# Mixer stage: input weights in 512-column groups, packed block weights, key/value units in halves, first input unit ahead of the state-space unit

## The edit

The input projection keeps the state-space unit and a unit of keys and values of the compressed blocks at 256 columns; the other columns are laid out in three groups of 496, 512 and 512 columns, each group held in two units (the upper and the lower half of the contraction), and each token half goes through both. There are 8 input units a layer where there were 9. The first unit is now the 256-column token unit, done half by half between the transposes of the normed rows; the state-space unit follows. The block weights are split as all others are; a 128 x 30 stationary tile holds the high and low parts of 15 blocks, multiplied by 256-column weights in fp32r, with one more 15-column matmul against the low weights, and the two 15-row results are added by the transposing matmul (`K_FOLD`). Key/value units are issued as two halves with small work between, the order of small work on all engines is rearranged, and the state-space output tiles are split earlier into a tile of their own.

```diff
-IN_UNITS = [[(I_S5, I_END)], [(I_CQ, I_CKV)], [(I_CKV, I_NQ)], [(I_NQ, I_KC)], [(I_KC, I_KW)],
-            [(I_KW, I_FQ), (I_FF, I_S5)], [(I_FQ, I_FK)], [(I_FK, I_FV)], [(I_FV, I_FF)]]
-N_IN = len(IN_UNITS)
+IN_GROUPS = [[(I_KC, I_KW)], [(I_CQ, I_NQ), (I_KW, I_FQ), (I_FF, I_S5)], [(I_NQ, I_KC), (I_FQ, I_FK)],
+             [(I_FK, I_FV), (I_FV, I_FF)]]
+N_IN = 2 * len(IN_GROUPS)
...
-                rows_transposed(1)
-                s, n, ns = mid(0)
-                unit_feature(s, n, ns, bank(0), FI_MIX)
-                row_scale(1)
-                token_unit(1)
+                def group_half(g, t, half):
+                    s, _, ns = mid(l, 2 * g + half)
+                    w = sum(b - a_ for a_, b in IN_GROUPS[g])
+                    if half == 0 and 2 * g + t > 2:
+                        pe.wait_ge(*E.at("proj_done", 2 * g + t))
+                    pe.wait_ge(*E.at(split_done[s], ns + 1))
+                    for k in range(KT // 2):
+                        c_ = slice(k * 2 * UC, k * 2 * UC + w)
+                        i = three([(x_tile(half * KT // 2 + k, t), (w_hi[s][:, c_], w_lo[s][:, c_]))], bank(t)[:, 0:w],
+                                  half == 0 and k == 0, half == 1 and k == KT // 2 - 1)
...
+                keep_clock(7, 2)
+                rows_of(1, 0, range(6))
+                first_rows_half(0, range(KT // 2))
+                rows_of(1, 0, (6, 7))
+                first_rows_half(0, range(KT // 2, KT)).then_inc(sem["proj_half"], 1)
+                rows_of(1, 1, range(6))
+                first_rows_half(1, range(KT // 2))
+                rows_of(1, 1, (6, 7))
+                s, _, _ = mid(l, 0)
+                first_rows_half(1, range(KT // 2, KT)).then_inc(sem[unit_done[s]], 1)
...
-                def phi_unit(m):
-                    s, n, _ = mid(m)
-                    q = m - M_PHI
-                    pe.wait_ge(*E.at(raw_in[s], 16 * (n + 1)))
-                    for k in range(CMP_KT):
-                        i = mm(bank(0)[0:NC_CMP, q * P:(q + 1) * P], bl[:, q // 2, k], raw[s][:, k * P:(k + 1) * P],
-                               k == 0, k == CMP_KT - 1)
+                def phi_unit(m):
+                    s, _, ns = mid(l, m)
+                    q = m - M_PHI
+                    j, half = q // 2, q % 2
+                    pe.wait_ge(*E.at(split_done[s], ns + 1))
+                    o = bank(0)[:, j * UC:(j + 1) * UC]
+                    for k in range(KT):
+                        b_ = blocks[j][:, half * KT + k]
+                        wh, wl = (w[s][:, k * UC:(k + 1) * UC] for w in (w_hi, w_lo))
+                        first, last = half == 0 and k == 0, half == 1 and k == KT - 1
+                        if first:
+                            mm(o[0:2 * NC_CMP], b_, wh, True, False)
+                        mm(o[0:NC_CMP], b_[:, 0:NC_CMP], wl, False, False)
+                        if not first:
+                            i = mm(o[0:2 * NC_CMP], b_, wh, False, last)
...
+                def kv_half(q, part):
+                    s, n, ns = mid(l, KV_UNITS[q])
+                    o = bank(KV_BANK[q])
+                    pe.wait_ge(*E.at(split_done[s], ns + 1))
...
                 probs_transposed(2)
-                times_values(2)
...
-                def mla_and_fox_transposed():
+                def two_groups_and_values():
                     pe.wait_ge(*E.at("grp_xn", 1))
-                    pe.wait_ge(*E.at("att_out", 4))
+                    pe.wait_ge(*E.at("att_tc_dve", 4))
                     mixer_transposed(MO_ORDER[2:4])
                     mixer_transposed(MO_ORDER[4:6])
+                    times_values(2)
```

More of the change, by code:

```diff
@@ L39 @@
 I_FQ, I_FK, I_FV, I_FF, I_S5, I_END = 1004, 1260, 1516, 1772, 1776, 2032
-IN_UNITS = [[(I_S5, I_END)], [(I_CQ, I_CKV)], [(I_CKV, I_NQ)], [(I_NQ, I_KC)], [(I_KC, I_KW)],
-            [(I_KW, I_FQ), (I_FF, I_S5)], [(I_FQ, I_FK)], [(I_FK, I_FV)], [(I_FV, I_FF)]]
-N_IN = len(IN_UNITS)
[L44 to L49, removed]
+IN_GROUPS = [[(I_KC, I_KW)], [(I_CQ, I_NQ), (I_KW, I_FQ), (I_FF, I_S5)], [(I_NQ, I_KC), (I_FQ, I_FK)],
+             [(I_FK, I_FV), (I_FV, I_FF)]]
+N_IN = 2 * len(IN_GROUPS)
+M_PHI = N_IN + 2
+KV_UNITS = [N_IN, N_IN + 1, *range(M_PHI + 4, M_PHI + 10)]
+KV_BANK = [1, 1, 1, 3, 0, 1, 0, 1]
+M_OUT = M_PHI + 10
 M_Q = M_OUT + 4
@@ L53, with slot_of @@
 SLOTS = 3
-PHI_M = list(range(M_PHI, M_PHI + 4))
 N_UNITS = 2 * 3 * FU + N_MID
-assert N_UNITS % SLOTS == 0 and 3 * FU % SLOTS == 0
-SLOT_USES = N_UNITS // SLOTS
 FFN_AT = (0, 3 * FU + N_MID)
[L62 to L68, removed]
+def slot_of(u, l):
+    return (u + l * N_UNITS) % SLOTS, u // SLOTS
+SLOT_USES = [len(range(s, N_UNITS, SLOTS)) for s in range(SLOTS)]
 _at = 0
@@ L352, in end, with mid, ffn_unit @@
                 assert self.name not in own_steps or self.k == own_steps[self.name], (self.name, self.k)
[L355 to L365, removed]
+        def mid(l, m):
+            return *slot_of(3 * FU + m, l), slot_of(3 * FU + m, l)[1]
+        def ffn_unit(l, f, role, i=0):
+            du, i0 = dict(first=(0, 0), second=(1, 0), a=(2, 1), b=(3, 1), down=(4, 0), last=(3 * FU - 1, 0))[role]
+            s, n = slot_of(FFN_AT[f] + du, l)
+            return s, i + (n - i0), i + (n - i0)
+        FILL = [0, 16, 32, 40, 48, 56, 60]
         FI_F1, FI_MIX, FI_MEM, FI_MO, FI_XA, FI_XO, FI_F2 = range(7)
@@ L438, in ffn_loads @@
                     else:
-                        load(room(*ffn_unit(f, "first")), base)
-                        load(room(*ffn_unit(f, "second")), base + 1)
+                        load(room(*ffn_unit(l, f, "first")), base)
+                        load(room(*ffn_unit(l, f, "second")), base + 1)
                     with sp.Fori(1, FU) as i:
[L442 to L445, removed]
+                        load(room(*ffn_unit(l, f, "a", i)), base + i * 3 - 1)
+                        load(room(*ffn_unit(l, f, "b", i)), base + i * 3)
+                        load(room(*ffn_unit(l, f, "down", i - 1)), base + i * 3 + 1)
+                    load(room(*ffn_unit(l, f, "last")), base + 3 * FU - 1)
                 ffn_loads(0)
                 for m in range(N_MID):
[L449 to L453, removed]
+                    s, n, ns = mid(l, m)
+                    sp.wait_ge(*E.at(split_done[s], ns))
                     load(s, 3 * FU + m)
@@ L675, in split_mid @@
                 def split_mid(m):
-                    split(*mid(m), IN_W[m] if m < N_IN else UC)
+                    split(*mid(l, m))
                 def y_squares(q):
@@ L722, in tanh_of @@
                     else:
-                        s, n_, _ = ffn_unit(f, "second") if isinstance(i, int) and i == 0 else ffn_unit(f, "b", i)
+                        s, n_, _ = ffn_unit(l, f, "second") if isinstance(i, int) and i == 0 else ffn_unit(l, f, "b", i)
                         act.wait_ge(*E.at(unit_done[s], n_ + 1))
@@ L765, in ffn_first @@
                     else:
[L766 removed]
+                        split(*ffn_unit(l, f, "a", 1))
                         fill_hi_of(3 * f, 1, range(6))
@@ L832, in _, with evac @@
                 y_squares(0)
+                fill_hi_of(1, 0, range(6))
                 h_square(1, 0)
-                fill_hi(1)
+                fill_hi_of(1, 0, (6, 7))
+                fill_hi_of(1, 1, range(6))
+                def evac(g, t):
+                    if t == 0:
+                        act.wait_ge(*E.at("proj_half", g + 1))
+                    else:
+                        s, n, _ = mid(l, 2 * g + 1 if g else 0)
+                        act.wait_ge(*E.at(unit_done[s], n + 1))
+                    if g == 0:
+                        act.wait_ge(*E.at("rstd_done", RSTD[N_PM] + t + 1))
+                    r_, at = rstd[N_PM][:, t:t + 1], 0
+                    for lo, hi in IN_GROUPS[g]:
+                        src = bank(t if g else 4 + t)[:, at:at + hi - lo]
+                        at += hi - lo
+                        if lo == I_FF:
+                            to = flog[:, t]
+                        elif lo == I_FV:
+                            to, src = vf[:, t, :, 0:HD], v3(src, "p (h d) -> p h d", h=H)
+                        else:
+                            to = pr3[:, t, lo:hi]
+                        i = a.activation(to, src, ACT.Copy, scale=r_)
+                    i.then_inc(sem["proj_done"], 1)
@@ L835, in _ @@
+                evac(0, 0)
+                fill_hi_of(1, 1, (6, 7))
                 h_square(1, 1)
                 load_gain(1)
-                def evac(m):
-                    s, n, _ = mid(m)
[L842 to L854, removed]
@@ L983, in _ @@
                 a.activation(gates, gates, ACT.Tanh, scale=0.5).then_inc(sem["gate_th"], 1)
-                evac_kv(9)
+                act.wait_ge(*E.at("nsa_t", 1))
+                a.activation(kc2[0:HD, :], bank(6)[0:HD], ACT.Copy).then_inc(sem["nsa_kc"], 1)
```

(136 more changed lines are left out.)

488 lines of the change are left out of this document (238 added, 250 removed).

## The program it belongs to

```python
def _token_mixing(u, w_in, ...):
    proj = u @ w_in                                   # 256 x 1024 @ 1024 x 2032
    p_mla, p_nsa, p_fox, p_s5 = jnp.split(proj, ...)
    o_mla = _mla(c_q, c_kv, k_pe, ...)                # latent attention, 4 heads
    o_nsa = _nsa(q_n, kc, vc, ksl, vsl, kw, vw, g_n, ...)
    o_fox = _fox(q_f, k_f, v_f, f_f, fox_f_b)         # attention with forget gates
    o_s5 = _s5(p_s5, ...)                             # state-space scan
    y = jnp.stack([o_mla, o_nsa, o_fox, o_s5], axis=2)
    y = _rmsnorm(y, group_g).reshape(B, S, MIX_WIDTH)
    return y @ w_out

# inside _nsa: 15 overlapping blocks of 32 tokens x 64, for keys and for values
def compress(t, j):
    blocks = t[:, blk_idx] + cmp_pos[j]
    hid = jax.nn.gelu(blocks.reshape(B, n_cmp, 32 * 64) @ phi_w1[j] + phi_b1[j])
    return hid @ phi_w2[j]
```

## Where the time went without the edit

| what | before |
|---|---|
| median of 3 runs | 1339.74 us |
| the profiled execution's own time | 1336.82 us |
| its span | 1335.0 us |
| PE busy | 1300.9 us (97%), 7348 matmuls |
| DVE / ACT / POOL busy | 823.0 / 665.3 / 239.6 us |
| chain that ended last | PE 90%, issue 3%, ACT 2%, DVE 2% |
| mean granted TensorE clock | 0.991 of full speed |
| PE idle from 203 to 432 us (first layer, mixer and cross attention), by all waits listed | 6.9 us |
| PE busy / DVE busy / ACT busy from 214 to 270 us | 55.39 / 36.98 / 25.10 us |
| granted clock 214 to 270, 270 to 297, 372 to 395, 395 to 420 us | 1.00, 0.94, 0.81, 0.90 |
| HBM over the span | 168 GB/s, 132 GB/s from 214 to 270 us |

### Its profile

How to read it: one execution, slowest core, us unless ns; L and a number is a source line. 1 busy time by engine, 2 the same in 40 slices (tenths; PEclk the granted TensorE clock), 3 DMA queues, 4 the chain that set the end, 5 groups by cost and what they waited for, 6 DMA issues and landing times.

```text
span 1335.0 us, 19566 instructions
## 1 busy us (share of the span) xinstructions
PE 1300.9 (97%) x7348; PEld 1125.5 (84%) x7348; DVE 823.0 (62%) x1141; ACT 665.3 (50%) x1085; POOL 239.6 (18%) x250
## 2 busy tenths in 40 slices
PE   7999999999999999999999999999999999999998
PEld 5887888989998978888878878899899888788886
DVE  5657856765546656555576587567655665755554
ACT  6455445463336454444364555454544454644443
POOL 1728902000002010000036197010000020100000
PEclk9999999999979999999999999999999999999999
DMA  9654644225323436555555545542353343555551
GB/s 342 247 189 157 212 166 174 95 95 193 126 92 127 155 130 258 184 187 185 187 199 190 184 171 185 184 150 94 118 214 105 113 175 113 221 189 189 189 189 63
DMA packets 32734, 224.81 MB, mean 168 GB/s; under 512 B 3616, under 2 KB 4128, under 8 KB 6816
## 3 DMA queue, kind: packets, MB, share of 16 engines
q1 hardware_dynamic: 30368, 211.37, 44.5%
q10 hardware_dynamic: 2304, 12.58, 2.5%
HBM read 221.84 MB, written 2.10 MB: 168 GB/s over the span
## 4 chain that ended last, share of the span: by engine, by line
PE 90%; issue 3%; ACT 2%; DVE 2%; POOL 1%; DMA 1%; SPq 0%; ACTq 0%; DVEq 0%; POOLq 0%
PE PS L1676 86%; PE PS L1802 1%; DVE w_lo L1139 1%; DMA raw<-in_weights 1%; PE PS L1969 1%; POOL st L515 1%; ACT work L959 0%; ACT x_hi L707 0%; ACT w_hi L666 0%; DVE h L1142 0%; PE PS L2073 0%; PE PS L1751 0%; PE PS L1896 0%; PE PS L2202 0%; PE PS L1954 0%
## 5 line engine op out<-in xcount | busy, mean ns | idle before, releaser
L1139 DVE TENSOR_TENSOR w_lo<-raw,w_hi 128x1024 fp32r<-128x1024 f32 (+3 forms) x382 | 484.3, 1312 | 216.7 <-ACT w_hi L666 213.4
L666 ACT ACTIVATE w_hi<-raw 128x1024 fp32r<-128x1024 f32 (+2 forms) x372 | 369.3, 1043 | 219.8 <-PE PS L1676 200.1
L1676 PE MATMUL PS<-w_hi,x_hi 128*128 128x512 f32 (+4 forms) x1248 | 457.2, 366 | 9.3 <-DVE w_lo L1139 5.6
L1676 PE MATMUL PS<-w_lo,x_hi 128*128 128x512 f32 (+4 forms) x1248 | 446.7, 358 | 0.0
L1676 PE MATMUL PS<-w_hi,x_lo 128*128 128x512 f32 (+4 forms) x1248 | 439.4, 358 | 0.0
L1676 PEld LDWEIGHTS PS<-w_hi,x_hi 128*128 128x128 f32 x1248 | 238.4, 191 | 46.9 <-DVE w_lo L1139 6.9
L1676 PEld LDWEIGHTS PS<-w_hi,x_lo 128*128 128x128 f32 x1248 | 237.8, 191 | 35.0
L1676 PEld LDWEIGHTS PS<-w_lo,x_hi 128*128 128x128 f32 x1248 | 238.6, 191 | 32.4 <-issue 0.5
L515 POOL TENSOR_SCALAR st<-st 128x1 f32<-128x1 f32 x32 | 25.5, 796 | 633.3 <-ACT proj L689 571.2
L1676 PE MATMUL PS<-w_hi,hid_hi 128*128 128x512 f32 x320 | 124.9, 390 | 0.0
L1676 PE MATMUL PS<-w_lo,hid_hi 128*128 128x512 f32 x320 | 124.5, 389 | 0.0
(11 more groups left out here) (271 smaller groups left out, 1375.3 us busy)
## 6 DMA issues: line engine op xcount, KB each, us to landing
raw<-in_weights SPq DMA_DIRECT2D x196, 1024.0 KB, 4.8
pmat<-in_mats ACTq DMA_DIRECT2D x3, 1664.0 KB, 7.8
gain<-in_post ACTq DMA_DIRECT2D x8, 512.0 KB, 3.7
zone<-mem_scratch ACTq DMA_DIRECT2D x2, 1024.0 KB, 4.8
raw<-in_weights SPq DMA_DIRECT2D x3, 512.0 KB, 7.6
h<-in_x SPq DMA_DIRECT2D x2, 512.0 KB, 6.3
zone<-in_mem SPq DMA_DIRECT2D x1, 1024.0 KB, 10.9
mem_scratch<-zone ACTq DMA_DIRECT2D x1, 1024.0 KB, 10.6
```

Of the source, the lines that this page charges most:

```text
L666: a.activation(o[:, c_], i[:, c_], ACT.Copy).then_inc(sem[hi_done[s]], 1)
L1139: return v.tensor_tensor(o, x_, y_, op)
L1676: return t_.matmul(o, a_, b_, start=first, stop=last)
```

## On the chip

Change in run time: -0.47%.

The changed kernel took 1332.43 us (median of 19 runs, 1328.64 to 1335.73) and the kernel before 1337.89 us (median of 19 runs, 1333.61 to 1342.98). The ratio is 0.9953 with a 95% interval of 0.994 to 0.9966: faster by about half a per cent. The forecast was 1312 us, and the time lies above its range of 1301 to 1325 us.

The account below looks back on a forecast made before the run. TensorE was taken to bound the kernel where the change acts, busy 55.39 of 56 us. Per layer 6.5 + 7 + 1.5 + 1 - 2 = 14 us, 28 us for both, gave 1312 us, range 1301 to 1325 us.

Parts of the forecast that it names:

- Input columns: Input units: regrouping token columns into wider matmuls cuts 44.6 to 38.2 us a layer, saving 6.5 us on TensorE's path.
- Block weights: Four block-weight units a layer: 16 fp32r matmuls each, 14.7 us down to 7.7 us, saving 7 us.
- Start of the stage: Gap of 1.31 us ahead of the second half's transposes filled with first-half matmuls; 1 to 2 us a layer, 1.5 summed.
- Small gaps and the moved product of attention and values: Key/value halves and moved product may fill small gaps and the low-clock stretch; 1 us a layer for all.
- New waits: TensorE's new waits for splits or banks may take back about 2 us a layer.
- The way to the other side: TensorE waits at each group for VectorE's splits and the clock falls: 16 us a layer lost, about 1344 us; slower 0.04.
- The granted clock: Stretch at a granted clock of 0.81 may be filled; shares 1 us a layer with the small gaps.

## Review

### Why the prediction was right or wrong

The main cause of the outcome: of 27 us saved on TensorE in the two layers' mixers, 19 us came back as waits of TensorE for VectorE and ScalarE that the new order had created, at a handful of places in their in-order queues. TensorE's waits in a layer's mixer rose from 5.2 to 15.2 and 14.3 us. With four instructions or waits issued elsewhere, and no work removed, the waits fell to 7.1 us a layer and the kernel took 1311.1 us instead of 1332.4 us. That is 26.9 us under the kernel before, close to the 28 us that the prediction had forecast: the saving was there, and the order of the changed kernel hid it.

**Input columns: right.** The prediction took 6.5 us a layer from halving the number of matmuls at the same total of columns. The timelines give 51.39 to 44.83 us and 51.97 to 44.82 us, 6.6 and 7.2 us.

**Block weights: right.** The prediction took 7 us a layer from multiplying them in fp32r and not in fp32; measured 14.38 to 7.74 and 14.36 to 7.64 us. With the block weights back in fp32 and all else as changed the kernel took 1352.3 us, 20 us more: 13.1 us of its profile's 25.4 us more stand in the block units themselves and 11 us in other matmuls at a lower granted clock.

**Start of the stage: nearly nothing.** The prediction gave 1.5 us for filling the gap of 1.31 us. Up to the end of the row-scale transposes the stage took 11.9 us before (204.17 to 216.06). After, it took 17.4 us (203.90 to 221.32) with one more unit of 5.76 us in it, so 11.7 us: a gain of 0.2 us. The gap of 1.31 us and the wait of 0.61 us ahead of the row scale became three waits of 0.31, 0.62 and 0.46 us, because TensorE now starts on tiles whose low parts VectorE makes one at a time.

**Small gaps and the moved product of attention and values: about right.** 1 us a layer was counted for these and for a stretch at a low clock together. The wait of 1.41 us ahead of the moved product is gone from both layers; no run moves it alone.

**New waits: the step that failed.** The prediction set them at about 2 us a layer; TensorE's waits grew by 9.9 and 9.1 us. It also wrote that VectorE has room, from its busy time of 37 of 56 us. VectorE does have room: 137 of 209 us after. But a busy share does not say when an engine gets to the one instruction that TensorE wants. The four large waits of the first layer are 10.9 of its 15.2 us; three at the start of the stage are 1.4 us and four small ones 2.8 us. What stands behind each of the four:

- 2.54 us. TensorE waits for the rearranged state-space input ahead of 16 transposes that do not read it. The rearrangement is one chain: a copy and a product on VectorE, eight copies on ScalarE, eight on VectorE. It ends 6.3 us after the transposes of the row scale (221.32 to 227.60 us), and 3.7 us of small matmuls stand between; before, one input unit and these 16 transposes stood there, 7.1 us. With only this wait moved behind the transposes and the next group's first half, the kernel took 1325.3 us, and nothing came later in its place.
- 2.35 us. VectorE splits a unit and runs two scans before it takes up the variance of the latent projections, which TensorE needs first. With the variance ahead of the scans 0.72 us was left, together with the other moves.
- 3.02 us. All input units are now done before the first attention; before, the last of them, 6 us of dense work, stood between the state-space gate and the memory rows. TensorE reaches the memory rows while VectorE does the maxima of the first attention, and ScalarE has been held up by a unit's high part that nobody needs yet. With that unit behind the memory rows 2.00 us was left.
- 3.03 us. The third key/value unit goes into the slot that the second block unit leaves at about 316.8 us; 3.3 us of small matmuls and scores stand between, where a copy of 2.0 us on ScalarE and a subtraction of 2.4 us on VectorE are needed, and on both engines the third block unit's stand first. With the other two block units multiplied first this wait was gone, and 0.67 us ahead of them and 0.81 us ahead of the fourth key/value unit were left.

VectorE's timeline after (start us, duration us, instruction, count, idle before) shows the first of these. It idles for 2.30 us while ScalarE copies, and TensorE, whose row follows, waits for its last copy:

```profile
222.05 0.70 DVE L1141 TENSOR_TENSOR PS<-PS,nsa_q 128x512 f32<-128x512 f32 x1
225.05 2.40 DVE L1313 COPY rope_t<-PS 32x128 f32<-32x128 f32 x8 [2.30 <-ACT rope_t L873]
```

```profile
227.60 0.63 PE L1933 MATMUL PS<-con,qk_a 128*128 128x128 f32 x4 [2.54 <-DVE rope_t L1313]
```

The last of the four is seen on ScalarE and VectorE. From 316.46 us ScalarE copies the third block unit and then the key/value unit, without a pause; VectorE subtracts for the block unit from 317.54 us and for the key/value unit from 320.60 us, and TensorE's wait ends at 323.10 us:

```profile
316.46 3.88 ACT L666 ACTIVATE w_hi<-raw 128x1024 fp32r<-128x1024 f32 x4
...
317.54 2.36 DVE L1141 TENSOR_TENSOR w_lo<-raw,w_hi 128x1024 fp32r<-128x1024 f32 x2 [0.64 <-ACT w_hi L666]
320.60 2.36 DVE L1141 TENSOR_TENSOR w_lo<-raw,w_hi 128x1024 fp32r<-128x1024 f32 x2
```

The Trainium skill, in "TensorE: Matmul & The Clock Gate", section "Architectural detail: the array is 16× 32×32, not 1× 128×128", says that ScalarE and VectorE take their instructions strictly first in, first out. The runs agree: with one unit's copy on ScalarE issued behind the memory rows, TensorE's wait for those rows fell from 3.02 to 2.00 us, and with the variance issued ahead of two scans on VectorE the wait for the latent projections fell from 2.35 to 0.72 us.

**The way to the other side: right in kind, wrong in cause and size.** It had TensorE wait for VectorE "whose queue now carries every split", at 16 us a layer. The waits came, at 9 to 10 us a layer, but for the greater part not from the splits. With the low parts of the block units formed over 128 of 2048 columns only, so that most of them are those of earlier weights, the kernel took 1332.0 us, as long as with all of them; the waits shrank by 3.0 us in the first layer and 2.6 us in the second, and the rest stayed. The price of 2 us a layer was not worked out for any place in the order.

**The granted clock.** The prediction gave it a part of 1 us a layer. The mean over the stage went from 0.95 to 0.98 in the first layer and from 1.00 to 0.98 in the second, so from the kernel before to the changed one it went up in one layer and down in the other. Before the wait of 3.03 us, from 317 to 320 us, the granted clock was 1.00; from 323.1 to 328.3 us it was 0.50, and the 256-column matmuls start 0.21 us apart, at 1.2 GHz; from 328.9 to 331 us it was 1.00 again, and they start 0.12 us apart, at 2.4 GHz:

```profile
323.45 0.41 PE L1675 MATMUL PS<-x_lo,w_hi 128*128 128x256 f32 x1
323.66 0.41 PE L1675 MATMUL PS<-x_hi,w_lo 128*128 128x256 f32 x1
...
330.47 0.28 PE L1675 MATMUL PS<-x_lo,w_hi 128*128 128x256 f32 x1
330.59 0.28 PE L1675 MATMUL PS<-x_hi,w_lo 128*128 128x256 f32 x1
```

Over the 19 runs of the changed kernel the mean clock went from 0.983 to 0.992 and the time from 1335.7 to 1328.6 us along with it. In the second layer the halves of key/value units that hold or follow the waits of 3.01 and 3.04 us took 4.5 and 4.2 us, where most others took 2.9 to 3.1 us; but a whole unit took 7.4 us instead of 5.9 with no wait ahead of it. How much of the clock is owed to the waits was not settled. In the profiles with the waits down to 7.1 us a layer it was 0.993 over the whole span, with the single wait moved 0.987, and of the changed kernel 0.992. In the kernel before it was 0.95 in the first layer and 1.00 in the second, with 5.2 us of waits in each.

### What to carry to other kernels

When the work on a saturated engine is shortened, the side work that it covered does not get shorter: go through the new order place by place, and ask of each wait which instruction on the other engines releases it, when that one can start at the earliest, and how many microseconds of dense work stand in between. A busy share of two thirds on the helping engines does not answer that. Put each wait at the first instruction that reads the data and not at the head of a group, and give a slot's next unit more cover than its copy and its subtraction take; here the same instructions in another order took 1311 us instead of 1332 us.

### What the runs showed of the hardware

- The fp32r matmuls with 128 x 128 stationary weights do not get cheaper in step with their columns: 192 and 160 columns both start 0.11 us apart and 256 columns 0.12 us, while 496 and 512 columns are 0.23 us apart. Units of 192 or 160 columns cost nearly what units of 256 do. The Trainium skill, in "TensorE: Matmul & The Clock Gate", section "LDWEIGHTS (loading the stationary operand)", sets a weight load at its columns over 1.2 in ns, an estimate of 107 ns for 128 of them; the step of 0.11 us at 192 and 160 columns agrees with that.
- A stationary tile of 30 or of 15 columns with 256 moving columns starts 0.12 us after the last one, no sooner than one of 128 columns, so that holding the high and low parts side by side in one tile saves a whole matmul: a block unit is 16 steps, 1.9 us, where three separate products for each of its eight tiles would be 24.
- A unit that TensorE reads unsplit holds its raw slot in this kernel until it has been read. With the block weights back in fp32, ScalarE stood idle for 6.54 us ahead of a later unit's copy, waiting for the transfer, and TensorE waited 5.10 us for that unit, where it had waited 3.03 us with split block weights.
